# The root of the retention's head norm: from ScalarE's logarithm and exponential to a power on GpSimd

### What is the reference?

```
q, k = rotary(q), rotary(k) * 64 ** -0.5
ret = chunkwise_retention(q, k, v)                     # chunks of 128 tokens, 8 heads of 64
ret = ret * lax.rsqrt(jnp.mean(ret * ret, axis=-1, keepdims=True) + EPS)   # per token and head
yb  = silu(gr) * ret.reshape(bsz, s, 512)
ya  = gelu(ga) * rg_lru(causal_conv4(xa))
m   = sigmoid(sa) * (ya @ w_branch_a) + sigmoid(sb) * (yb @ w_branch_b)
x   = x + m @ w_out
x   = x + square(relu(rmsnorm(x) @ w_ff1)) @ w_ff2
```

### What does the change do?

The square of the retention output is scaled by a half on the way in (so the sum is a quarter of the sum of squares), and the root is then two GpSimd operations on 128x8, an addition of 16 EPS and a power of minus one half. ScalarE's logarithm and exponential on 128x8 and the table calls with them are gone. VectorE's multiplication waits on GpSimd instead of ScalarE.

```diff
-                a.activation(out=sqr, in_=psum(("o", st, t)), func=AF.Square).then_inc(sems["a_s2"], 1)
+                a.activation(out=sqr, in_=psum(("o", st, t)), func=AF.Square,
+                             scale=0.5).then_inc(sems["a_s2"], 1)
...
-            def ret_norm(st, t):
-                c = 4 * (st - NST) + t
-                tables(LN)
-                q.wait_ge("d_rd", c + 1)
-                a.activation(out=ssq, in_=ssq, func=AF.Ln, bias=epsc, scale=1.0 / 64.0).then_inc(sems["a_l2"], 1)
-                q.wait_ge("a_l2", c + 1)
-                a.activation(out=ssq, in_=ssq, func=AF.Exp, bias=lnq, scale=-0.5).then_inc(sems["a_e2"], 1)
...
                 gr_tanh(st, 0)
-                tables(LN)
                 value(st, 2)
                 qk(st, 1)
                 ret_square(st, 0)
                 state_bf16(1)
-                ret_norm(st, 0)
                 decays(st, 0)
                 gr_tanh(st, 1)
-                tables(LN)
                 value(st, 3)
                 qk(st, 2)
                 ret_square(st, 1)
                 state_bf16(2)
-                ret_norm(st, 1)
                 decays(st, 1)
...
                 gelu(st, 3)
-                ret_norm(st, 2)
                 ret_out(st, 0)
                 decays(st, 3)
...
                 for j in range(4):
                     factor(st, j)
-                ret_norm(st, 3)
                 state_bf16(4)
...
                         if c + 1 < 4 * NST:
                             state_bf16(c + 1)
-                        ret_norm(nx, t)
...
             def ret_scale(st, t):
                 c = 4 * (st - NST) + t
-                q.wait_ge("a_e2", c + 1)
+                q.wait_ge("p_rn", c + 1)
...
+            v.memset(eps16, 16.0 * EPS).then_inc(sems["d_one"], 1)
+            v.memset(mhalf, -0.5).then_inc(sems["d_one"], 1)
...
+            def ret_root(st, t):
+                c = 4 * (st - NST) + t
+                q.wait_ge("d_one", 6)
+                q.wait_ge("d_rd", c + 1)
+                p.tensor_tensor(out=ssq, in0=ssq, in1=eps16, op=ALU.add).then_inc(sems["p_se"], 1)
+                q.wait_ge("p_se", c + 1)
+                p.tensor_tensor(out=ssq, in0=ssq, in1=mhalf, op=ALU.pow).then_inc(sems["p_rn"], 1)
...
                 decayed_k(st, 1)
                 rope("k", st, 3)
                 state_decay(st, 1)
+                ret_root(st, 0)
                 rope("q", st, 3)
                 decayed_k(st, 2)
                 ret_gate(st, 0)
                 state_decay(st, 2)
+                ret_root(st, 1)
                 decayed_k(st, 3)
                 ret_gate(st, 1)
                 state_decay(st, 3)
+                ret_root(st, 2)
                 ret_gate(st, 2)
+                ret_root(st, 3)
                 gated_in(st, 0)
                 gated_in(st, 1)
                 ret_gate(st, 3)
...
                     if nx:
                         state_decay(nx, t)
+                        ret_root(nx, t)
                         for c in ((), (1, 2), (3,), (4, 5))[t]:
                             square_sum("nf", st, c)
                         ret_gate(nx, t)
```

More of the change, by code:

```diff
@@ L357, in build_nc @@
     wibd = sb("wibd", [128, 512], BF16)
-    small = sb("small", [128, 24])
+    small = sb("small", [128, 40])
     nsp, n4sp, n8sp = small[:, 0:4], small[:, 4:8], small[:, 8:12]
     hbr, hbi = small[:, 12:16], small[:, 16:20]
-    sixt, epsc, onec, lnq = small[:, 20:21], small[:, 21:22], small[:, 22:23], small[:, 23:24]
+    sixt, epsc, onec = small[:, 20:21], small[:, 21:22], small[:, 22:23]
+    eps16, mhalf = small[:, 24:32], small[:, 32:40]
     PB = [nc.alloc_psum_tensor(f"psP{i}", [128, 512], F32).ap() for i in range(2)]
@@ L598, in build_nc @@
              + ["a_sq", "a_pr", "a_ln", "a_rs", "a_xa", "a_tap", "a_gg", "a_v", "a_gr", "a_tr", "a_ti", "a_a", "a_a2", "a_mu",
-                "a_qt", "a_kt", "a_s2", "a_l2", "a_e2", "a_stb", "a_yb", "a_sa", "a_sb", "a_raw", "a_rl", "a_sp"]
+                "a_qt", "a_kt", "a_s2", "a_stb", "a_yb", "a_sa", "a_sb", "a_raw", "a_rl", "a_sp"]
              + ["d_one", "d_zero", "d_par", "d_h", "d_v", "d_xf", "d_cv", "d_u", "d_sc", "d_hs", "d_flag", "d_r1", "d_rope", "d_gr",
                 "d_qd", "d_sct", "d_kv", "d_st", "d_rd", "d_t2", "d_pa", "d_pb", "d_wo", "d_f2"]
-             + ["p_cst", "p_h", "p_sq", "p_xcb", "p_um", "p_hs", "p_ya", "p_rope", "p_kdc", "p_st", "p_yb", "p_m", "p_hid"]
+             + ["p_cst", "p_h", "p_sq", "p_xcb", "p_um", "p_hs", "p_ya", "p_rope", "p_kdc", "p_se", "p_rn", "p_st", "p_yb", "p_m", "p_hid"]
              + ["l_xa0", "l_xa1", "l_xb0", "l_xb1", "l_xc0", "l_xc1", "l_h0", "l_h1", "l_h2", "l_h3", "l_ya", "l_yb", "l_half", "l_ca", "l_cb", "l_cs", "l_cs2", "s_oa", "s_ob"]
@@ L1827, in _ @@
             v.memset(sixt, 1.0 / 16.0).then_inc(sems["d_one"], 1)
-            v.memset(lnq, math.log(0.25)).then_inc(sems["d_one"], 1)
+            v.memset(eps16, 16.0 * EPS).then_inc(sems["d_one"], 1)
+            v.memset(mhalf, -0.5).then_inc(sems["d_one"], 1)
             for j in range(4):
```

### Where does the old version spend its time?

The page is one execution under the profiler, slowest core; times in us unless marked ns, Lnnn a source line. Parts: engine busy times, 40 slices in busy tenths (PEclk is TensorE's granted clock), DMA queues, the critical chain, the costliest instruction groups (busy, mean ns, idle before and its releaser), DMA issues.

```text
span 1085.4 us, 16740 instructions; the slowest of 8 cores (1078.7 to 1085.4 us)
## 1 busy us (share of the span) xinstructions
PE 1014.8 (93%) x5308; PEld 480.5 (44%) x5308; DVE 515.9 (48%) x775; ACT 499.5 (46%) x807; POOL 466.2 (43%) x479
## 2 busy tenths in 40 slices
PE   4898897879999999999999999999999999999997
PEld 1343333334444445444444454444444444474456
DVE  2879997664655414236554143355651432440013
ACT  3888983484545534234455342344554333233211
POOL 1243245346439844215288532062686430426400
PEclk9999999899999999999999999999999999999999
DMA  8899989555969994476467845763777466569632
GB/s 180 240 232 187 196 146 129 105 185 117 193 141 159 164 220 116 175 261 175 101 143 146 181 112 174 249 193 111 154 148 165 117 173 214 118 116 160 164 105 78
DMA packets 25924, 174.78 MB, mean 161 GB/s; under 512 B 2896, under 2 KB 5072, under 8 KB 6992
## 3 DMA queue, kind: packets, MB, share of 16 engines
q0 software_dynamic: 8976, 73.93, 42.2%
q1 hardware_dynamic: 16000, 93.50, 26.2%
q10 hardware_dynamic: 864, 6.29, 1.4%
HBM read 229.28 MB, written 27.26 MB: 236 GB/s over the span
## 4 chain that ended last, share of the span: by engine, by line
PE 73%; DVE 7%; issue 6%; DMA 5%; ACT 5%; POOL 3%; DVEq 0%; ACTq 0%; POOLq 0%; SPq 0%
PE psF L903 19%; PE psF L890 16%; PE psP L726 11%; PE psP L748 8%; PE psF L849 3%; DMA sb_wring<-scr 3%; PE psF L726 3%; PE psX L841 3%; PE psY L841 2%; DVE sb_R L1506 2%; DMA sb_wring<-wblk 2%; ACT L957 1%; PE psS L716 1%; PE psP L882 1%; PE psF L882 1%
## 5 line engine op out<-in xcount | busy, mean ns | idle before, releaser
L890 PE MATMUL psF<-sb_h,sb_wring 128*128 128x512 bf16 x976 | 221.1, 379 | 2.5 <-ACT sb_rl L1226 2.2
L903 PE MATMUL psF<-sb_hid,sb_wring 128*128 128x512 bf16 x928 | 209.6, 379 | 0.0
L1965 POOL TENSOR_TENSOR sb_hid<-sb_rl 128x512 bf16<-128x512 f32 x128 | 137.5, 1078 | 128.3 <-ACT sb_rl L1226 125.5
L726 PE MATMUL psP<-sb_h,sb_wring 128*128 128x512 bf16 x608 | 151.7, 389 | 13.2 <-DVE sb_h L1456 8.9
L748 PE MATMUL psP<-sb_wring,sb_h 128*128 128x512 bf16 x592 | 143.2, 386 | 11.8 <-DMA sb_wring<-scr 7.0
L890 PEld LDWEIGHTS psF<-sb_h,sb_wring 128*128 128x128 bf16 x976 | 95.0, 98 | 118.9 <-issue 5.3
L1226 ACT ACTIVATE sb_rl<-psF 128x512 f32<-128x512 f32 x124 | 73.6, 596 | 140.8 <-PE psF L890 107.9
L903 PEld LDWEIGHTS psF<-sb_hid,sb_wring 128*128 128x128 bf16 x928 | 88.3, 98 | 98.6
L726 PEld LDWEIGHTS psP<-sb_h,sb_wring 128*128 128x128 bf16 x608 | 59.7, 99 | 93.9 <-issue 30.1
L1620 DVE TENSOR_TENSOR sb_x<-psF,sb_x 128x512 f32<-128x512 f32 x53 | 36.5, 689 | 133.2 <-PE psF L903 119.9
L748 PEld LDWEIGHTS psP<-sb_wring,sb_h 128*128 128x128 bf16 x592 | 57.6, 99 | 83.2 <-issue 18.8
(11 more groups left out here) (225 smaller groups left out, 1468.4 us busy)
## 6 DMA issues: line engine op xcount, KB each, us to landing
sb_wring<-scr SPq DMA_DIRECT2D x67, 1024.0 KB, 7.1
sb_wring<-wblk POOLq DMA_DIRECT2D x52, 1024.0 KB, 11.6
scr<-wblk POOLq DMA_DIRECT2D x13, 1024.0 KB, 18.0
sb_x<-xt SPq DMA_DIRECT2D x10, 1024.0 KB, 18.1
outT<-sb_x ACTq DMA_DIRECT2D x6, 1024.0 KB, 6.7
scr<-sb_wring SPq DMA_DIRECT2D x5, 1024.0 KB, 31.1
sb_x<-xt POOLq DMA_DIRECT2D x2, 1280.0 KB, 9.0
sb_x<-xt SPq DMA_DIRECT2D x4, 512.0 KB, 8.2
```

What stands on the lines that cost most here:

```text
L726: ins = pe.matmul(out, lhsT=w3[:, c, cols], rhs=h1(st)[:, c, :], start=(c == 0), stop=(c == 7))
L890: ins = pe.matmul(out, lhsT=w3[:, c, (u % 4) * 128:(u % 4 + 1) * 128], rhs=H[1][:, c, :], start=(c == 0), stop=(c == 7))
L903: ins = pe.matmul(out, lhsT=w3[:, f, :], rhs=hid[:, f, :], start=(f == 0), stop=(f == 31))
L1965: p.tensor_tensor(out=hid[:, u, :], in0=rl[u % 2], in1=rl[u % 2], op=ALU.mult).then_inc(sems["p_hid"], 1)
```

### How long did it take before?

| what | value |
|---|---|
| time, median of 3 | 1086.81 us (1085.48 to 1086.87) |
| the profiled execution, its own time | 1086.92 us |
| its span on the slowest core | 1085.4 us |
| TensorE matmul, busy | 1014.8 us (93%) |
| VectorE busy | 515.9 us (48%) |
| ScalarE busy | 499.5 us (46%) |
| GpSimd busy | 466.2 us (43%) |
| ScalarE's table loads | 50 of 1283 ns, 64.2 us |
| TensorE busy from 195 to 255 us (rest of the first full tile's retention) | 49.24 of 60 us |
| TensorE busy from 390 to 455 us (retention inside a second feed-forward product) | 65.00 of 65 us |

### What was predicted before the run?

The prediction took TensorE to set the end, with gaps only in the first full tile: 3.0 us at most given back, about 2 us lost, so about 0.8 us less, 1086.0 us, with a range of 1083.2 to 1091.0 us.

### What happened to the run time?

Slower: a run takes 0.64% more time than it did.

The changed kernel took 1093.53 us (median of 4 runs, 1093.08 to 1093.95), the kernel before 1086.84 us beside it. The ratio is 1.0064, with a 95% interval of 1.0046 to 1.0081: slower by 0.64%, about 7.0 us (the two medians differ by 6.7). The profiled execution took 1093.9 us, its slowest core 1092.3 us from first to last instruction.

What follows compares the result with a forecast made beforehand.

Steps and rivals of the forecast that it cites:

- TensorE sets the end: In the three later tiles TensorE is busy throughout the stretch with the retention, so ScalarE's saving there is worth nothing.
- the tile with gaps: The first full tile, where TensorE has gaps; only there was the change expected to count.
- three table loads of 1.28 us: In the first full tile ScalarE was to make three fewer table loads of 1.28 us, and eight fewer small operations.
- 3.0 us of gain at most: First full tile: 1.06 us wait on ScalarE's eviction plus up to 1.9 us for the recurrent branch, 3.0 us at most.
- I estimate 0.5 to 1 us for addition and power on 128x8: Length of GpSimd's new root, estimated from a plain GpSimd operation of 1.04 us on 128x512; no row had the power.
- about 2 us lost: First full tile: first and third roots queue on GpSimd, come 1 to 1.5 us late, and part reaches TensorE.
- two waits of TensorE for the recurrent branch: First full tile: two waits of 0.97 us, up to 1.9 us given back; the scans stand behind the last head norm's scale.
- The wait of 1.06 us for ScalarE's eviction: First full tile: a 1.06 us wait on ScalarE's eviction that fewer table loads and small operations there can give back.
- The third root's queue: First full tile: the third root stands on GpSimd behind the state decay ending at 230.44 us, 1 to 1.5 us late.
- a root up to 2.6 us later than now is free: Later tiles: GpSimd's gate ended at 411.28 us, the transpose needing it began at 413.92 us, so that delay costs nothing.
- The way to the other side: Power worked out element by element, 4 us or more, stalls TensorE: about 1100 us; slower by over 0.2% had chance 0.30.

### Why was the prediction wrong?

**Main cause.** The kernel became slower because a root on GpSimd takes 2.0 us (0.20 us of addition and 1.65 us of power, with a short gap), where ScalarE took 0.7 us, and because it was put in places where its lateness is passed on: in the first full tile behind a state decay and a gate, in the three later tiles ahead of a pair sum that was ready. With the power replaced by a multiplication the ratio to the kernel before fell from 1.0064 to 0.9994; with the power kept and three places in GpSimd's order changed it fell to 0.9998. With both edits it was 0.9966. So length and place make the loss together, and either alone uses up the gain of the change.

**What bounds the kernel, and where the change can act.** The forecast said that TensorE sets the end, that the tile with gaps counts, and that three table loads of 1.28 us go. That held: loads fell from 50 to 47, three fewer in that tile. It allowed 3.0 us of gain at most. With a short operation and a good place 2.4 us were gained in the stretch of the first full tile from the first chunk's tanh to the last product of the recurrent branch, near that size.

**The step that failed first: "I estimate 0.5 to 1 us for addition and power on 128x8".** This was sized from a multiplication of 128x512 in 1.04 us. The addition did take 0.20 us. The power took 1.65 us on the same eight elements per partition, eight times as long, so the length of one operation of GpSimd said nothing of another's. The forecast's sum for the first full tile was at most 3.0 us given back and about 2 us lost. Up to the end of the fourth chunk's sums of squares that tile lost 4.9 us, and behind that point 0.9 us came back: together the 4.0 us by which the stretch grew. With addition and multiplication, 0.55 us in all, and the same places in the order, it lost 1.8 us and got back 2.2, and the kernel came out at 0.9994 of the kernel before; the forecast, 1086.0 us against 1086.81, is 0.9993. The sum was thus right for the operation assumed and wrong for the one used.

**A gain priced by the wrong waits.** A part of the gain, up to 1.9 us, was to be two waits of TensorE for the recurrent branch, 0.97 us each. A wait of 0.97 us stands after the change and with the short operation too, since GpSimd's products there start 1.34 us apart as before. The forecast had named the chain rightly: the scans stand on VectorE behind the last head norm's scale. What the change gave is that this chain starts sooner after the fourth chunk's sums of squares, by 0.9 us with the power and 2.2 with the multiplication. That the gain came near the forecast's size is in part luck. The wait of 1.06 us for ScalarE's eviction did go.

**The third root's queue.** The forecast had it behind the state decay and 1 to 1.5 us late. The cause was named rightly, but the queue moves with what feeds it: the first root had already delayed TensorE, so the transpose ahead of the gate ahead of the decay came later as well. The root ended 6.5 us after its input. VectorE, which stood idle 3.31 us for the third chunk's root before, stood idle 6.07 us. Moving the first and third root forward, with the power at full length, took the ratio from 1.0064 to 1.0022.

**The second failed step: "a root up to 2.6 us later than now is free" in the later tiles.** In the last chunk the root is late by 1.4 us and yet TensorE waited 0.67 us for the gate, in each of three tiles, where it had not waited at all. The slack of 2.6 us was read from the first chunk, where no pair sum stands between root and gate. In the last chunk two do, and the slack was 2.1 us. The new root, which stands ahead of them in GpSimd's list and waits for its own input, kept GpSimd idle for 6.66 us while the first pair sum was ready, and the gate came 2.7 us late. With that pair sum put ahead of the root the later tiles took what they took before (799.8 us from the first full tile's merge to the last norm, against 802.8 after and 799.7 before), and the ratio fell to 1.0033.

**The way to the other side.** The forecast gave a chance of 0.30 to slower by over 0.2%, and named as the strongest way there a power of 4 us or more, for about 1100 us. The direction of that rival was right and its threshold was not: 1.65 us was enough.

**Choice of the engine, and what a table load is worth.** The Trainium skill, in "GPSIMD Engine Reference", section "Engine selection", sends elementwise additions, multiplications and maxima on a tile to VectorE and calls GpSimd about half as fast for operations with two inputs. No run here had the power on VectorE, so whether it would be shorter there stays open, and the trace gives another ratio, of the power to the addition, both on GpSimd: 1653 to about 200 ns. The Trainium skill, in "ScalarE: Activation LUTs", section "What ACT_TABLE_LOAD costs", gives a load as about 1283 ns with another 1380 ns of drain. The first figure is the trace's to the nanosecond. The second does not show here: the copy after the load at 211.21 us began at 212.50 us, 1.29 us later, so the measurement decides, and three loads are worth 3.9 us of ScalarE's time, the 1.28 us each of the forecast.

### What carries over to other kernels?

Before work goes to an engine whose time for that very operation no row shows, measure that operation on its real shape; a neighbour's rate is no bound. An operation that waits for its input on an engine that works through its list in order costs twice, by its length and by what is kept behind it: look at every item between its old and new place, in the worst chunk and not the first, and put ready work ahead of it. And a slack read on a schedule holds only for a delay that comes alone; here the first root's delay fed the third's.

### What did the runs show of the hardware?

- GpSimd's power on 128x8 took 1637 to 1669 ns over 16 calls. The addition on the same tile took 0.20 us alone, but 1.12 us at 219.25 us, while VectorE's scan ran from 218.52 to 220.37 us; a copy of one column on GpSimd took 1.12 us under a scan and 0.18 us without. Both ended within 0.01 us of the end of the scan:

```profile
218.52 1.85 DVE L1493 TENSOR_TENSOR_SCAN sb_gg<-sb_hid,sb_hstate,sb_gg 128x512 f32<-128x512 f32 x1
219.25 1.12 POOL L1919 TENSOR_TENSOR sb_ssq<-sb_ssq,sb_small 128x8 f32<-128x8 f32 x1
220.51 1.65 POOL L1921 TENSOR_TENSOR sb_ssq<-sb_ssq,sb_small 128x8 f32<-128x8 f32 x1
...
249.68 4.42 DVE L1493 TENSOR_TENSOR_SCAN sb_hid<-sb_hid,sb_hstate 128x512 f32<-128x512 f32 x2 [1.24 <-POOL sb_hid L1870]
252.97 1.12 POOL L1874 COPY sb_hstate<-sb_hid 128x1 f32<-128x1 f32 x1
254.04 1.27 POOL L1883 TENSOR_TENSOR sb_yaT<-sb_h,sb_hid 128x512 bf16<-128x512 f32 x1
255.25 0.18 POOL L1874 COPY sb_hstate<-sb_hid 128x1 f32<-128x1 f32 x1
```

  The Trainium skill, in "GPSIMD Engine Reference", section "Key points", says that the two engines share their paths to SBUF and get in each other's way when a VectorE instruction reads two inputs there. These rows agree with it; no run here took the scan away.
- TensorE's clock fell to its lower level, 1.2 GHz of 2.4, at the same products in both kernels. After the change TensorE was busy 0.84 of 2.60 us from 223.00 us on, and the eight matmuls that then began, after a wait of 1.66 us, took 3.57 us with a granted clock of 0.50; before, they took 3.49 us after a wait of 1.56 us, with 0.52. A wait did not always bring it: at 236.99 us, after 2.54 us of waiting, the clock stayed at 1.00, and eight matmuls took 1.89 us.

```profile
225.67 3.57 PE L727 MATMUL psP<-sb_h,sb_wring 128*128 128x512 bf16 x8 [1.66 <-DVE sb_sgr L1557]
...
237.89 1.89 PE L727 MATMUL psF<-sb_h,sb_wring 128*128 128x512 bf16 x8
```
